# Three leading gate tiles of the third branch, cut into pieces of two products between the steps of the triangular inverses

**Profile.** The page is one execution under the profiler, slowest core; times in us unless marked ns, Lnnn a source line. Parts: engine busy times, 40 slices in busy tenths (PEclk is TensorE's granted clock), DMA queues, the critical chain, the costliest instruction groups (busy, mean ns, idle before and its releaser), DMA issues.

```text
span 3532.6 us, 47598 instructions
## 1 busy us (share of the span) xinstructions
PE 3460.4 (98%) x19963; PEld 2907.9 (82%) x19963; DVE 1550.0 (44%) x3005; ACT 487.0 (14%) x1114; POOL 44.5 (1%) x82
## 2 busy tenths in 40 slices
PE   9999999999999999999999999999999999989999
PEld 8888888888888998888878877777778888877788
DVE  1426621335376452513336637525233366374243
ACT  1012200011011101021001112112120010121111
POOL 1000000000000000000000000000000000000000
PEclk9999999999999999999999999999999999999999
DMA  6443343533544103644435433333444354433341
GB/s 208 143 144 119 112 151 119 164 123 102 165 133 141 52 27 120 212 143 141 145 106 160 144 120 96 98 117 108 156 137 149 107 162 145 138 103 100 125 137 72
DMA packets 436015, 454.29 MB, mean 129 GB/s; under 512 B 25211, under 2 KB 412720, under 8 KB 435280
## 3 DMA queue, kind: packets, MB, share of 16 engines
q1 hardware_dynamic: 433408, 444.68, 39.8%
q0 software_dynamic: 2096, 5.19, 0.4%
q10 hardware_dynamic: 320, 1.70, 0.1%
HBM read 449.45 MB, written 2.10 MB: 128 GB/s over the span
## 4 chain that ended last, share of the span: by engine, by line
PE 89%; DVE 6%; DVEq 2%; issue 1%; ACT 1%; POOL 0%; DMA 0%; ACTq 0%; POOLq 0%
PE bank L1814 25%; PE bank L279 18%; PE bank L376 10%; PE bank L1925 9%; PE bank L410 5%; PE bank L308 3%; PE bank L1989 3%; PE bank L1493 3%; PE bank L1053 3%; PE bank L292 2%; DVE wk L2400 1%; DVEq L2197 1%; PE bank L1898 1%; PE bank L1976 1%; DVE wk L2355 1%
## 5 line engine op out<-in xcount | busy, mean ns | idle before, releaser
L1814 PE MATMUL bank<-xnT,ring 128*128 128x272 f32 (+2 forms) x4992 | 1133.9, 389 | 0.0
L1814 PEld LDWEIGHTS bank<-xnT,ring 128*128 128x128 f32 (+1 forms) x4992 | 941.2, 189 | 178.3 <-issue 0.7
L279 PE MATMUL bank<-xnT,ring 128*128 128x272 f32 (+1 forms) x2816 | 633.2, 388 | 1.6 <-ACT wk L803 1.0
L279 PEld LDWEIGHTS bank<-xnT,ring 128*128 128x128 f32 x2816 | 534.7, 190 | 99.7 <-issue 3.3
L376 PE MATMUL bank<-xnT,ring 128*128 128x256 f32 x1536 | 342.7, 382 | 0.7 <-ACT wk L1227 0.7
L376 PEld LDWEIGHTS bank<-xnT,ring 128*128 128x128 f32 x1536 | 289.7, 190 | 40.9 <-ACT wk L1227 1.1
L1925 PE MATMUL bank<-G,ring 128*128 128x272 f32 (+1 forms) x1024 | 242.3, 389 | 0.0
L1925 PEld LDWEIGHTS bank<-G,ring 128*128 128x128 f32 x1024 | 192.1, 191 | 36.1 <-issue 3.6
L410 PE MATMUL bank<-G,ring 128*128 128x256 f32 x768 | 166.3, 379 | 0.0
L410 PEld LDWEIGHTS bank<-G,ring 128*128 128x128 f32 x768 | 145.8, 190 | 19.9
L459 DVE RECIPROCAL G<-G 128x272 f32<-128x272 f32 (+3 forms) x25 | 149.4, 5977 | 2.2 <-issue 0.4
(11 more groups left out here) (537 smaller groups left out, 2970.5 us busy)
## 6 DMA issues: line engine op xcount, KB each, us to landing
ring<-in_w_in SPq DMA_DIRECT2D x156, 2048.0 KB, 8.2
ring<-in_w_out SPq DMA_DIRECT2D x32, 2048.0 KB, 8.7
ring<-in_w_br SPq DMA_DIRECT2D x12, 2048.0 KB, 8.4
ring<-in_w_out SPq DMA_DIRECT2D x16, 1024.0 KB, 10.9
G<-in_x POOLq DMA_DIRECT2D x2, 1024.0 KB, 9.4
wk<-in_pool_w POOLq DMA_DIRECT2D x2, 1024.0 KB, 9.0
ring<-in_w_in SPq DMA_DIRECT2D x4, 512.0 KB, 5.2
out<-G SPq DMA_DIRECT2D x8, 256.0 KB, 2.2
```

Of the source, the lines that this page charges most:

```text
L279: mm = pe.matmul(bank[j][:, first:T], ring[:, s, k, j * P:(j + 1) * P], rhs[:, k, first:T], start=(k == 0), stop=(k == KT - 1))
L1814: mm = pe.matmul(out_, ring[:, s, k, c:c + m], xnT[:, k, first:T], start=(k == 0), stop=(k == KT - 1))
```

**Starting point.**

| | before |
|---|---|
| median of the timed runs | 3537.24 us (3536.61 to 3539.99) |
| the profiled execution | 3534.39 us, span 3532.6 us |
| PE busy | 3460.4 us, 98% of the span |
| DVE busy | 1550.0 us, 44% |
| ACT busy | 487.0 us, 14% |
| chain that ended last, by engine | PE 89%, DVE 6%, DVEq 2% |
| chain, lines of this part | L376 (gates) 10%, L1053 (64x64 products) 3% |

**Task.**

```python
def rwkv7_chunk(s_mat, inp):
    r, k, v, lw, a_, b = inp
    ...
    l_ab = jnp.einsum('bhtd,bhsd,bhtsd->bhts', a_, b, d_strict)
    l_ak = jnp.einsum('bhtd,bhsd,bhtsd->bhts', a_, k, d_strict)
    rhs = (jnp.einsum('bhtd,bhdv->bhtv', a_ * jnp.exp(cw_prev), s_mat)
           + jnp.einsum('bhts,bhsv->bhtv', l_ak, v))
    u = lax.linalg.triangular_solve(jnp.eye(length, dtype=rhs.dtype) - l_ab, rhs,
                                    left_side=True, lower=True, unit_diagonal=True)
    ...
# 16 heads of width 64, 16 meta positions and 4 chunks of 64; everything is float32
merged = (jax.nn.sigmoid(g_a) * (y_a @ w_br[l, 0])
          + jax.nn.sigmoid(g_b) * (y_b @ w_br[l, 1])
          + jax.nn.sigmoid(g_c) * (y_c @ w_br[l, 2]))   # g_c = 2048 columns of xn @ w_in
```

**Patch.** Of the 64 products at the head of the branch, 16 (one tile) stay there. The other 48 (three tiles) are issued between the steps: after the offsets of step i+1 and ahead of the wait for step i come two products, in 22 steps, and four in the last. ScalarE takes the three tiles out after it has copied the turned blocks. Amount and order of all other work are the same.

```diff
-        FILL = [64, 8, 16, 16, 64]
+        FILL = [16, 8, 16, 16, 64]
+        STEP_FILL = 48
 
         def rwkv_pe(pe):
...
             for i, (m, q) in enumerate(STEPS):
                 if i + 1 < len(STEPS):
                     offsets(i + 1)
+                gate_products(pe, 2 if i < len(STEPS) - 1 else STEP_FILL - 2 * i)
                 ready(1 if i < 2 else 3 if i == 20 else 2)
                 y = turned_y[i % 2]
...
             act.drain()
             act.nop().then_inc(S["rk_tok"], 1)
+            gates(STEP_FILL)
             for c in range(NC):
                 gates(3 * FILL[1])
```

**Effect.** Run time stayed within half a per cent, up by 0.25%.

| | before | after |
|---|---|---|
| median of 13 runs each | 3537.23 us (3533.71 to 3542.97) | 3544.62 us (3540.45 to 3552.14) |
| ratio, 95% interval | | 1.0025 (1.0017 to 1.0032) |
| the profiled execution, span | 3534.39 us, 3532.6 us | 3543.1 us, 3541.2 us |

The kernel became slower by 7.4 us in the medians; the ratio stands at 8.8 us, and its interval spans 6.0 to 11.3 us (0.0025, 0.0017 and 0.0032 of 3537). Single executions of one and the same kernel lie up to 12 us apart: the five of the changed kernel above 3547 us had a mean granted clock of 0.994 or 0.995, the other eight 0.996 to 0.998.

A forecast was written before the change was run, and what follows sets the result against it. TensorE was taken to bound the kernel. The moved products sum to nothing (20.9 us off the head, the same into the steps), and 23 pieces at 0.32 us add 7.4 us: 3544.7 us, range 3541.5 to 3547.5.

The forecast's parts named there:

- the price of a piece: Gate products set among 64x64 products in the steps: about 0.32 us each, 23 pieces adding 7.4 us.
- There is nothing to fill between the steps: Within the steps: TensorE busy 10.00 of 10.00 us, waits for VectorE already covered by the next step's offsets.
- The two gaps beside the steps: TensorE idle 0.17 us ahead of the first offsets and 0.84 us behind the last step; both stay.
- The products moved sum to nothing: Head and steps: 48 products take 20.9 us off the head and put the same time into the steps.
- The shorter head: Head of the branch: it hid no VectorE work that the remaining 16 products, 7.0 us, would not hide.
- About 0.20 + 0.12 us at the two edges of a piece: Changes between full-array and 64x64 products, read from the chunk loop: about 0.32 us together for each piece in the steps.
- one weight load left bare at each edge: At each piece's two edges: what the price of about 0.20 + 0.12 us looks like, an uncovered weight load.
- The strongest rival, edges that are the chunk loop's own waits: In the steps, two-product pieces cost nothing and 1 us of gaps closes: 3536 us; no separate chance given.

**Why the prediction was right.**

**The cause.** The kernel is slower because 48 gate products were cut into 23 pieces and set among 64x64 products, and each piece costs a fixed 0.33 us of TensorE time. From the first gate product of the head to the last update of the steps the trace has 116.91 us before and 124.43 us after: 7.52 us, or 0.327 for each of 23 pieces, against 7.4 us in the medians (3537.23 to 3544.62). That forecast and median lie only 0.1 us apart is in part luck, as the ratio's interval spans 6.0 to 11.3 us and the changed kernel's single executions 12 us; what bears the forecast out is the price of a piece, 0.32 us forecast and 0.31 to 0.34 measured. With the same products and other numbers of pieces that stretch grew as follows:

| pieces among the steps | growth (us) | apart from it | per piece (us) | kernel's ratio to before |
|---|---|---|---|---|
| 1 of 48 | 1.87 | 1.56 idle | 0.31 | 0.9995 (0.9986 to 1.0005) |
| 12 of 4 | 4.46 | 0.40 idle | 0.34 | 1.0017 (1.0007 to 1.0026) |
| 23: 22 of 2 and one of 4 (the change) | 7.52 | | 0.327 | 1.0025 (1.0017 to 1.0032) |
| 23, placed ahead of the offsets | 8.93 | 1.56 lower clock | 0.32 | 1.0020 (1.0009 to 1.0031) |
| 45: 44 of 1 and one of 4 | 14.90 | | 0.331 | 1.0044 (1.0027 to 1.0061) |

**"There is nothing to fill between the steps": right.** In ten microseconds within the steps TensorE was busy for 10.00 before and after. VectorE's time fell from 7.66 to 4.95 us in ten: the pieces made VectorE wait, not TensorE wait less. The two gaps beside the steps were forecast to stay and did, 0.17 to 0.18 us and 0.84 to 0.84 us.

**"The products moved sum to nothing": right.** From the start of the head to the first offsets it took 59.12 us before and 38.29 us after: 20.83 us less, where 20.9 were forecast. The shorter head uncovered no wait. With the 48 products moved in one piece the kernel took 3535.37 us, beside 3535.79 us for the kernel before on the same chip.

**"About 0.20 + 0.12 us at the two edges of a piece": right, the second a little low.** The prices were read from the loop over the chunks, where both shapes already alternated, and carried over to pieces a quarter as long. They don't depend on the length. In a long row a gate record takes 27.63 / 128 = 0.216 us; pieces of 2, 4, 8 and 96 records took 0.63, 1.06, 1.92 and 20.92 us, which is 0.20 more than 0.216 for each record every time. In the tightest rows of 64x64 products 96 records took 2.80 us; behind a piece they took 2.94, and 32 took 1.08 where 0.93 would do: 0.14 to 0.15 coming back, not 0.12. That this is one weight load left bare at each edge, as the prediction put it, the records don't bear out as it stands (see "What the edge is").

**The strongest rival, edges that are the chunk loop's own waits: wrong.** It would have left the steps free of the price and closed 1 us of gaps, at 3536 us. With the pieces moved ahead of the offsets, where no mask of VectorE is waited for, 96 records still took 2.94 us behind a piece and the kernel 3543.97 us.

**What the edge is.** The sizes suggest one bare load at each edge: a full-array load took 191 ns and a 64x64 load 135 ns in the changed kernel (mean), and the edges are 0.20 and 0.14 us. The starts of the records say otherwise. TensorE's order of time at one piece (L376 are the gate products, L1054 the 64x64 products, PEld the loads):

```profile
1231.90 0.73 PEld L376 LDWEIGHTS bank<-xnT,ring 128*128 128x128 f32 x4
1231.90 1.13 PE L376 MATMUL bank<-xnT,ring 128*128 128x256 f32 x4
...
1232.96 1.94 PEld L1054 LDWEIGHTS bank<-tok 64*64 64x64 f32 x64 [0.33 <-DVEq L1283]
1232.97 2.08 PE L1054 MATMUL bank<-tok 64*64 64x64 f32 x64
```

At both edges the first load and the first product begin together, at 1231.90 and at 1232.96 to 1232.97 us, and by the starts of the single records in the trace each edge has two parts. First nothing new begins for 0.09 to 0.10 us beyond the usual step: the first gate product starts 0.148 us behind the last 64x64 product, where 0.052 is usual, and the first 64x64 product 0.309 us behind the last gate product, where 0.216 is usual. Then the first product holds up the second: by 0.10 us going in (0.320 us from start to start in place of 0.216) and by 0.05 us coming back (0.107 in place of 0.058 for a pair). That is 0.20 and 0.14 us, the same to 2 ns at every change between the two at the full clock in the five kernels with pieces in the steps, and in the chunk loop of the kernel before. The second part goes with the load, 0.10 us for 128 columns and 0.05 for 64, and may be what is bare of it; the first is the same both ways, and what TensorE does in it, finishing the products in flight or something else, the trace does not show. No run separates the two. It isn't the PSUM bank, which changes with every batch of 64x64 products, nor the number of columns alone: ahead of the steps, 64x64 products with 128 columns (a pair every 0.109 us) give way to ones with 64 (every 0.058 us) with no longer step between.

The load engine is done with the piece at 1231.90 + 0.73 = 1232.63 us and starts its next load only at 1232.96, 0.33 us later. This is not the 0.33 us of a piece, which it equals by chance: most of it is the last gate product, 0.216 us, under which the next load would lie in a long row. The wait named there, for VectorE's drain in L1283, is not the reason: with 45 pieces the same 0.33 us stood 36 times (11.9 us in all) before loads for which the trace names no wait. The Trainium skill (TensorE: Matmul & The Clock Gate, Part 3, The mechanism) says that a load is pulled ahead of products in flight when its row group doesn't conflict with theirs or when it goes into a background buffer. Within one shape the trace agrees: gate records follow each other in 0.216 us with loads of 0.191, each load 0.21 us ahead of its product. At a change of shape the load was not ahead; which of the two conditions fails there no run here shows. The fixed price per piece is what was measured.

**What to carry to other kernels.**

Work moved in between the steps of another engine's chain gains only what its own engine stands idle there: read that idle time in the stretch itself, and don't infer it from the waits in the code. Changing between full-array and 64x64 float32 products cost 0.33 us per excursion in this kernel, whatever its length, so fill with few long pieces; 48 products in one piece cost nothing measurable, in 45 pieces 15 us of the trace. TensorE's busy share doesn't show such a price (10.00 us in ten with and without the pieces); part of it shows as idle time of the weight loads behind each piece.

**What the runs showed of the hardware that had not been expected.**

**A lower clock around the small products.** After the steps come 32 records of 16-row products. Behind or within them the granted clock fell to 0.50, which is 1.2 GHz, for some microseconds, in the kernel before too: the 32 records took 3.67 us there and 4.19 to 5.36 us in the other five kernels. With the pieces ahead of the offsets it fell once before them as well, at the end of the steps, just behind products with 32 rows. That the thin products are the reason is not shown, as no run left them out. Before:

```profile
1292.00:1294.00 2.00, 2.00 (x16) 1.61 (x13) 0.00 (x0) 0.00 (x0) 0.00 (x0) 0.50 0.00 0
1294.00:1296.00 2.00, 2.00 (x9) 1.75 (x8) 0.00 (x0) 0.00 (x0) 0.00 (x0) 0.84 0.00 0
```

After, the low stretch lasted longer:

```profile
1298.00:1300.00 2.00, 2.00 (x20) 1.05 (x18) 1.05 (x3) 0.00 (x0) 0.00 (x0) 0.50 1.10 349
1300.00:1302.00 2.00, 2.00 (x28) 1.79 (x25) 0.00 (x0) 0.00 (x0) 0.00 (x0) 0.50 0.30 92
1302.00:1304.00 2.00, 2.00 (x7) 1.55 (x6) 0.00 (x0) 0.00 (x0) 0.00 (x0) 0.50 0.00 0
1304.00:1306.00 2.00, 2.00 (x10) 1.76 (x9) 0.00 (x0) 0.00 (x0) 0.00 (x0) 0.91 0.00 0
```

From the last update to the long row of gate products at the branch's end it is 100.66 us before and 102.28 us after, 1.62 us which the profiled span holds beside the 7.52 (its 8.6 us are these two and 0.5 less elsewhere). It is not the pieces' price: with a single piece early in the steps, and the same instructions from there on, that stretch took 102.28 us too, in a kernel whose median was that of before. It was 102.28 or 102.29 us in all five kernels with 16 products at the head, each traced once; whether the shorter head has a part in it stays open.

**A gap that no wait explains.** With the products in one piece TensorE stood still for 1.56 us in the middle of the 64x64 products, at 1236.01 us, and with twelve pieces for 0.40 us at 1238.17. In both a 2 MB load of gate weights was under way, which before the change fell into the head and the work right behind it. In the changed kernel the same load was issued at 1237.07 us, also among the steps, and no such gap followed. What TensorE lacked in the two gaps the profile does not show, and no run isolated it. One candidate is its supply of instructions: in the steps of the kernel before, a load of the instruction queue (q8, 16 KB) began after every 112 to 142 matrix records, but across the gap of 1.56 us 233 records passed from one to the next, across that of 0.40 us 182. Against it, 170 passed in the changed kernel, 184 with 45 pieces and 188 with the pieces ahead of the offsets, without such a gap.
